# First shift computed in column groups, with the input requested and normed ahead of it

**Profiler page.** One profiled execution on the slowest core, in us unless ns is written; L12 is line 12 of the kernel. 1 busy time (PEld: TensorE's weight loads), 2 busy tenths in 40 slices (PEclk: granted clock), 3 DMA queues, 4 the chain that ended last, 5 costly groups with the idle time before them and its releaser, 6 DMA issues.

```text
span 453.2 us, 6538 instructions; the slowest of 8 cores (445.2 to 453.2 us)
## 1 busy us (share of the span) xinstructions
PE 418.9 (92%) x1992; PEld 315.4 (70%) x1992; DVE 322.6 (71%) x544; ACT 220.9 (49%) x331; POOL 20.6 (5%) x44
## 2 busy tenths in 40 slices
PE   4968999999999999999997998889988899999993
PEld 1335978677877687763497998765466788878882
DVE  2238865777775977765569999986679988768853
ACT  2076652434343433355733395562585555656631
POOL 1000000000000000000050250100000000000000
PEclk9995899999999999999898887768888888888887
DMA  7999999699999999999055995822989699999101
GB/s 204 301 358 334 338 345 331 197 317 336 349 336 330 343 283 323 338 349 310 4 153 199 294 332 233 256 116 103 314 289 315 176 323 350 347 346 348 63 0 46
DMA packets 16968, 120.39 MB, mean 266 GB/s; under 512 B 1891, under 2 KB 2019, under 8 KB 2468
## 3 DMA queue, kind: packets, MB, share of 16 engines
q1 hardware_dynamic: 16934, 119.97, 79.3%
HBM read 119.44 MB, written 0.52 MB: 265 GB/s over the span
## 4 chain that ended last, share of the span: by engine, by line
PE 71%; DVE 11%; issue 6%; DMA 5%; ACT 5%; DVEq 0%; ACTq 0%; SPq 0%
PE pgu L1166 16%; PE py L1225 9%; PE pgu L1164 7%; PE ph L1141 5%; PE ph L1237 5%; PE pgu L1308 4%; PE pgu L1313 4%; PE pgu L1309 4%; DVE w_lo L669 4%; DMA x_own_sb<-x_own 3%; PE py L1202 3%; PE py L1203 3%; PE py L1204 3%; DVE raw L684 2%; DMA raw<-ada 1%
## 5 line engine op out<-in xcount | busy, mean ns | idle before, releaser
L1166 PE MATMUL pgu<-h,w_hi 128*128 128x384 f32 (+1 forms) x464 | 150.5, 392 | 4.8 <-DVE gs L995 3.3
L669 DVE TENSOR_TENSOR w_lo<-raw,w_hi 128x2048 fp32r<-128x2048 f32 x64 | 145.3, 2284 | 13.4 <-ACT w_hi L423 13.4
L423 ACT ACTIVATE w_hi<-raw 128x2048 fp32r<-128x2048 f32 (+1 forms) x68 | 124.8, 1854 | 0.2 <-DMA raw<-w_in 0.2
L1164 PE MATMUL pgu<-h,w_lo 128*128 128x192 f32 (+1 forms) x406 | 106.2, 262 | 0.1
L1166 PEld LDWEIGHTS pgu<-h,w_hi 128*128 128x128 f32 x464 | 90.5, 200 | 11.1 <-issue 11.1
L1164 PEld LDWEIGHTS pgu<-h,w_lo 128*128 128x128 f32 x406 | 82.5, 203 | 0.5 <-issue 0.5
L684 DVE SCALAR_TENSOR_TENSOR raw<-raw,silu_c 128x1024 f32<-128x1024 f32 x52 | 62.7, 1220 | 11.7 <-DMA raw<-ada 11.7
L1141 PE MATMUL ph<-raw,silu_col 128*1 128x256 f32 x160 | 42.2, 427 | 6.1 <-DMA raw<-ada 6.1
L1225 PE MATMUL py<-raw,hf_buf 128*128 128x512 f32 x88 | 42.3, 605 | 0.0
L1308 PE MATMUL pgu<-w_hi,h 128*128 128x512 f32 x88 | 39.5, 449 | 2.1 <-DVE w_lo L669 1.2
L1141 PEld LDWEIGHTS ph<-raw,silu_col 128*1 128x1 f32 x160 | 14.1, 91 | 34.6 <-issue 23.8
(11 more groups left out here) (198 smaller groups left out, 484.2 us busy)
## 6 DMA issues: line engine op xcount, KB each, us to landing
raw<-ada SPq DMA_DIRECT2D x36, 1024.0 KB, 11.1
raw<-gu SPq DMA_DIRECT2D x22, 1024.0 KB, 15.7
raw<-dn SPq DMA_DIRECT2D x22, 1024.0 KB, 13.0
raw<-g SPq DMA_DIRECT2D x22, 1024.0 KB, 14.4
raw<-w_in SPq DMA_DIRECT2D x7, 1024.0 KB, 12.7
raw<-w_out SPq DMA_DIRECT2D x4, 1024.0 KB, 13.7
x_own_sb<-x_own SPq DMA_DIRECT2D x1, 512.0 KB, 15.8
y<-x_own_sb SPq DMA_DIRECT2D x2, 256.0 KB, 2.1
```

The costliest lines, as they stand in the source:

```text
L423: act_fn(split_of(b)[0][:, first:end], src[:, first:end], ACT.Copy).then_inc(hi_r, 1)
L669: TTo(lo, raw_at(b)[0], hi.bitcast(F32), ALU.subtract).then_inc(lo_r, 1)
L1164: mm(to, wlo[:, w], h_hi, start=False, stop=False)
L1166: last = mm(at, whi[:, w], h_k, start=k == 0, stop=k == KT - 1)
```

**Timings so far.**

- median of 3 runs: 454.2 us (452.76 to 454.52)
- profiled execution, its own time: 454.7 us
- its slowest core, which the profile shows (core 6): span 453.2 us
- spans of the 8 cores: 445.2 to 453.2 us
- TensorE busy with products: 418.9 us, 92%
- VectorE, ScalarE, GpSimd busy: 322.6, 220.9, 20.6 us
- moved by DMA: 120.39 MB, 266 GB/s on average
- mean granted TensorE clock, core 6: 0.876 of full speed

**Reference program.**

```python
mod = (silu(c) @ ada_w + ada_b).reshape(B, 9, 1, D)       # c: one vector, D = 1024

def sublayer(x, i, fn):
    shift, scale, gate = mod[:, 3*i], mod[:, 3*i + 1], mod[:, 3*i + 2]
    h = rms_norm(x, norm_pre[i]) * (1.0 + scale) + shift
    return x + RES_WEIGHTS[i] * gate * rms_norm(fn(h), norm_post[i])

x = sublayer(x, 0, lambda h: swiglu(h, ffn1_w_gate, ffn1_w_up, ffn1_w_down))
x = sublayer(x, 1, lambda h: token_mixer(h, ...))          # convolution and attention heads
x = sublayer(x, 2, lambda h: swiglu(h, ffn2_w_gate, ffn2_w_up, ffn2_w_down))
```

**Modification.** SyncE asks for x right behind the two small inputs, where it stood behind four blocks, and the first blocks of the stream change places: scale and shift blocks alternate, and the last shift block comes ninth. The shift is worked out block by block, 256 features at a time: eight products, whose stationary operand is 32 columns wide (`silu_pad`, one column of silu and 31 of zeros), go to four groups of 32 output rows, two to a group; ScalarE copies the 128 x 256 result, and two products with a column of ones add the groups and give two columns. The transposes stand ahead of most of that, in other banks. Unit 0 of the first FFN is cut into chunks of two input tiles, placed between the products of the shift; scale and shift are finished 256 features at a time.

```diff
--- before.py
+++ after.py
@@ -120,7 +120,7 @@
        ("in", 6), ("out", 0), ("out", 1), ADA2[4], ("out", 2), ADA2[5], ("out", 3), ("g2", 0, 0), ADA2[6], ADA2[7],
        *GATE_2[:ROW_BLOCKS[8]], ("g2", 0, 1), ("row", 2)]
 
-STREAM = [ADA0[n] for n in (0, 1, 4, 2, 3, 5, 6)] + [("gu", 0), ADA0[7], ("gu", 1)]
+STREAM = [ADA0[n] for n in (0, 4, 1, 5, 2, 6)] + [("gu", 0), ADA0[7], ADA0[3], ("gu", 1)]
 for unit in range(NF):
     STREAM += unit_down(unit) + unit_blocks(0, unit) + ADA1[unit]
 STREAM += MIX
@@ -174,8 +174,9 @@
         gate_b = sb("gate_b", [P, D])
         pT = xn
         silu_c = sb("silu_c", [P, D])
-        silu_col, tanh_col = sb("silu_col", [P, KT]), sb("tanh_col", [P, KT])
-        c_row = x_halo[0:1, :]
+        silu_pad, tanh_col = sb("silu_pad", [P, KT, 32]), sb("tanh_col", [P, KT])
+        silu_col = silu_pad[:, :, 0]
+        c_row = gate_b[0:1, :]
         gB, uB = sb("gB", [P, TOK[0]]), sb("uB", [P, TOK[0]])
         gs, us = sb("gs", [P, TOK[0]]), sb("us", [P, TOK[0]])
         th, sg, a_f = sb("th", [P, 2 * P]), sb("sg", [P, 2 * P]), sb("a_f", [P, 2 * P])
@@ -237,7 +238,7 @@
         s_view = sbuf_s[:, :].rearrange("p (i k) -> p i k", i=NH)
 
         gate_buf = (ybuf, gate_b, x_halo)
-        mod_row = xn[0:1, :]
+        first_row = xn[:, 0:2 * PAIR].rearrange("p (i n) -> p i n", i=2)
 
 
         raw_in = [sem(f"raw_in{i}") for i in range(RAW)]
@@ -305,6 +306,17 @@
             n = AT[b]
             return raw[:, n % RAW, :], raw_in[n % RAW], 16 * (n // RAW + 1)
 
+        def first_at(n):
+
+            at = 512 * (n % 2)
+            return ph[:, at:at + PAIR], ph[:, at + PAIR:at + PAIR + 2]
+
+        def t_bank(s, jj):
+
+            if s == 0 and jj >= 2:
+                return py[:, (jj - 2) * 512:(jj - 1) * 512]
+            return bank(jj if s else jj + 2)
+
         def used(b):
 
             if b[0] == "gu":
@@ -328,7 +340,7 @@
 
         def mods_at(m, j=KT - 1):
 
-            return m + 1 + (m > 1 or m == 1 and j >= KT // 2)
+            return m + 7 if m > 1 else (3, 4, 6, 8)[j // 2]
 
         def wait_split(eng, b):
 
@@ -341,6 +353,8 @@
         def _(sp):
             sp.dma_start(c_row[:, :], c_d).then_inc(c_in, 16)
             sp.dma_start(cols[:, :], cols_d).then_inc(cols_in, 16)
+            sp.dma_start(x_own[:, :], x_own_d).then_inc(x_in, 16)
+            sp.dma_start(x_halo[0:HALO, :], x_halo_d).then_inc(xh_in, 16)
             sources = {"ada": lambda b: ada_d[b[1]], "row": lambda b: rows_d[b[1] - 1], "gu": lambda b: gu_d[b[1]], "g2": lambda b: g2_d[b[1], b[2]],
                        "dn": lambda b: dn_d[b[1]][b[2]], "in": lambda b: in_d[b[1]], "out": lambda b: out_d[b[1]]}
             for n, b in enumerate(STREAM):
@@ -361,10 +375,6 @@
                 if b[0] == "row":
                     dst = dst[0:1, :]
                 sp.dma_start(dst, sources[b[0]](b)).then_inc(landed, 16)
-                if n == 3:
-                    sp.wait_ge(c_mm, 1)
-                    sp.dma_start(x_own[:, :], x_own_d).then_inc(x_in, 16)
-                    sp.dma_start(x_halo[0:HALO, :], x_halo_d).then_inc(xh_in, 16)
             for n in range(2):
                 d = slice(n * D // 2, (n + 1) * D // 2)
                 sp.wait_ge(x1_r, 3 + n)
@@ -379,6 +389,7 @@
             pool.memset(ssq[:, :, :], 1.0)
             pool.memset(root[:, :, :], 1.0)
             pool.memset(eps_col[:, :], EPS)
+            pool.memset(silu_pad[:, :, :], 0.0)
             one(pool.memset(ident[:, :], 0.0))
             pool.affine_select(out=ident[:, :], in_=ident[:, :], compare_op=ALU.not_equal, fill=1.0,
                                base=0, pattern=[[-1, P]], channel_multiplier=1).then_inc(const_r, 1)
@@ -431,10 +442,12 @@
 
             loads = iter(range(8))
 
-            def modulation_row():
-
-                a.wait_ge(row_mm, ADA)
-                act_fn(mod_row, ph[0:1, :], ACT.Copy).then_inc(row_r, 1)
+            def first_copy(n):
+
+                a.wait_ge(row_mm, n + 1)
+                if n >= 2:
+                    a.wait_ge(col_mm, n - 1)
+                act_fn(first_row[:, n % 2, :], first_at(n)[0], ACT.Copy).then_inc(row_r, 1)
 
             def load_table(fn):
 
@@ -473,7 +486,7 @@
                     a.wait_ge(h_lo_r, n - 1)
                 for i in range(2):
                     j = 2 * jj + i
-                    last = act_fn(hf[:, n % 2, i * T:(i + 1) * T], bank(jj)[:, i * T:(i + 1) * T], ACT.Identity,
+                    last = act_fn(hf[:, n % 2, i * T:(i + 1) * T], t_bank(s, jj)[:, i * T:(i + 1) * T], ACT.Identity,
                                   bias=modcol[:, 3 * s, j:j + 1], scale=amul[:, s, j:j + 1])
                 one(last)
                 act_fn(h_view(s)[:, 2 * jj:2 * jj + 2, 0:T],
@@ -552,12 +565,16 @@
             act_fn(ybuf[:, :], pgu[:, 0:D], ACT.Tanh, scale=0.5).then_inc(thc_r, 1)
             pre_norm(0)
             first_hats()
-            modulation_row()
+            for n in range(2):
+                first_copy(n)
+            h_hi(0, 0)
+            first_copy(2)
+            h_hi(0, 1)
+            h_hi(0, 2)
             for half in range(2):
-                h_hi(0, half)
                 split_hi(HALVED[0], half * D, (half + 1) * D)
-            for jj in range(2, 4):
-                h_hi(0, jj)
+            first_copy(3)
+            h_hi(0, 3)
             for half in range(2):
                 split_hi(HALVED[1], half * D, (half + 1) * D)
             ffn1()
@@ -683,9 +700,7 @@
                 half = src[:, r * D:(r + 1) * D]
                 STT(half, half, 1.0, silu_c[:, :], ALU.mult, ALU.mult,
                     accum_out=modacc[:, m, j:j + 1]).then_inc(ada_used, 1)
-                if m == 1 and j % 4 == 3:
-                    modulation(m, j - 3, j + 1)
-                elif m not in (1, 7) and j == KT - 1:
+                if m not in (1, 7) and j == KT - 1:
                     modulation(m, 2 * ROW_BLOCKS.get(m, 0), KT)
 
             def adas(blocks):
@@ -697,14 +712,14 @@
 
                 s, part, at = m // 3, m % 3, slice(first, end)
                 if m == 0:
-                    dve.wait_ge(col_mm, 1)
+                    dve.wait_ge(col_mm, end // 2)
                 else:
                     dve.wait_ge(ada_used, 2 * (DVE_ADAS.index(("ada", ADA * m + (end - 1) // 2)) + 1))
 
                 def of(n):
                     return cols[:, n + first:n + end]
 
-                ins = STT(modcol[:, m, at], ph[:, at] if m == 0 else modacc[:, m, at], 0.5, of(ADAB + KT * m),
+                ins = STT(modcol[:, m, at], first_at(first // 2)[1] if m == 0 else modacc[:, m, at], 0.5, of(ADAB + KT * m),
                           ALU.mult, ALU.add)
                 if part == 1:
                     one(ins)
@@ -787,7 +802,7 @@
                     dve.wait_ge(h_lo_r, n - 1)
                 for i in range(2):
                     j = 2 * jj + i
-                    last = TS(hf[:, n % 2, i * T:(i + 1) * T], bank(jj)[:, i * T:(i + 1) * T],
+                    last = TS(hf[:, n % 2, i * T:(i + 1) * T], t_bank(s, jj)[:, i * T:(i + 1) * T],
                               amul[:, s, j:j + 1], modcol[:, 3 * s, j:j + 1], ALU.mult, ALU.add)
                 one(last)
                 input_at[n] = one.mark(nc.vector.tensor_copy(
@@ -934,23 +949,31 @@
 
 
             dve.wait_ge(thcol_r, 1)
+            dve.wait_ge(const_r, 1)
             STT(silu_col[:, :], tanh_col[:, :], 1.0, cols[:, CCOL:CCOL + KT], ALU.add, ALU.mult).then_inc(silucol_r, 1)
             constants()
             dve.wait_ge(thc_r, 1)
             STT(silu_c[:, :], ybuf[:, :], 1.0, pgu[:, 0:D], ALU.add, ALU.mult).then_inc(silu_r, 1)
             dve.wait_ge(silu_r, 1)
-            adas(ADA0[4:5])
             first_norms()
-            adas(ADA0[5:6])
-            modulation(0, 0, KT)
+            adas(ADA0[4:6])
+            for jj in range(2):
+                modulation(1, 2 * jj, 2 * jj + 2)
+            for jj in range(2):
+                modulation(0, 2 * jj, 2 * jj + 2)
+            h_lo(0, 0)
+            h_lo(0, 1)
             adas(ADA0[6:7])
-            h_lo(0, 0)
-            split_lo_half(HALVED[0], 0)
-            ada(ADA0[7], 0)
-            h_lo(0, 1)
-            ada(ADA0[7], 1)
-            split_lo_half(HALVED[0], 1)
-            h_input(0, 2)
+            modulation(1, 4, 6)
+            modulation(0, 4, 6)
+            h_lo(0, 2)
+            for half in range(2):
+                split_lo_half(HALVED[0], half)
+            adas(ADA0[7:8])
+            modulation(1, 6, 8)
+            modulation(0, 6, 8)
+            h_full(0, 3)
+            h_lo(0, 3)
             for half in range(2):
                 split_lo_half(HALVED[1], half)
             ffn1()
@@ -1116,8 +1139,6 @@
 
                 T = TOK[s]
                 pe.wait_ge(xhat_r, s + 1)
-                if s == 0:
-                    pe.wait_ge(silu_r, 1)
                 if s == 1:
                     pe.wait_ge(gb_r, 1)
```

(69 more changed lines are left out.)

**After the run.** The kernel now needs 2.3% less time.

| | before | after |
|---|---|---|
| median of 20 runs | 454.23 us (452.61 to 455.13) | 450.53 us (441.0 to 453.08) |
| ratio, without the slower executions | | 0.9773 (0.9747 to 0.98), that is 443.9 us |
| profiled execution, its own time | 454.7 us | 450.09 us |
| spans of its 8 cores | 445.2 to 453.2 us | 434.6 to 448.5 us |
| mean granted clock of its cores | 0.872 to 0.897 | 0.958 to 0.972 on six, 0.913 and 0.916 on two |

The ratio leaves out the executions of the changed kernel in which cores of one die ran at a lower clock than the others and took clearly longer; they take 447 to 453 us, and they are why its median lies above 443.9. Of the six that it keeps, three have no core under a mean clock of 0.95 (441.0 to 443.6 us), and three have two or four cores at 0.91 to 0.92 (444.2 to 445.0 us).

A forecast was written before the change was run, and what follows sets the result against it. The prediction took TensorE, busy without a gap from unit 1 on, to bound the kernel, and the weight stream to bound unit 1's start. Starting 4.9 us earlier, less half a microsecond lost later, gave 449.8 us, range 446.5 to 452.8.

The forecast's parts named there:

- half a microsecond is lost later: After the earlier start of unit 1: half a microsecond taken off for tight buffers and a warm clock that ends earlier.
- From unit 1 on all is as before, so an earlier start is an earlier end: From unit 1, about 50.2 us, TensorE is long busy without a gap; an earlier start ends earlier if weights keep up.
- The way to the other side that was named: Sparse TensorE work keeps half clock past units 1 and 2 (2 us each), column groups run serially (3.6 us): 456 us.
- The start gains 4.9 us: Unit 1 of the first FFN starts at about 45.3 us in place of 50.2, 4.9 us earlier.
- The stream bounds the start; the last block of the shift lands near 37 us: Before unit 1: the last shift block, ninth, 9.9 MB with x at 0.334 MB per us, lands near 37 us.
- Four column groups take 1 to 2 us, doubled at half clock: The last shift block's 8 products, in four column groups, cost 1 to 2 us, doubled at half clock, say 2.5.
- The clock is at half while the input is made, and that costs 1.2 to 2.3 us in the last tiles: Ahead of unit 1: clock at half from about 31 to 49.2 us; the last four up-tiles take 1.2 to 2.3 us.

**Why the prediction missed the size.**

The forecast was one sum: unit 1 of the first FFN begins 4.9 us earlier, half a microsecond is lost later, so 449.8 us. Measured: 0.9773 of the kernel before, 443.9 us. Two of its steps missed, in opposite directions: the start gave less than forecast, and a stage that the sum left alone gave far more.

**The main cause of the measured 10.3 us is TensorE's clock in the second half of the kernel, not the start.** In the profile of the kernel before every core was granted 0.81 for all or most of the second FFN, and the 20 runs beside it took as long as that execution; in the changed kernel's profile six of eight cores had 1.00 from 380 to 430 us. A core of each that began the first FFN's down products at the same 59.1 us differ by 11.0 us in span, of which the second FFN is 9.1 (115.8 against 106.7 us). Within the changed kernel's profile, too, a core at 0.79 takes 117.2 us for the second FFN and one at 1.00 takes 106.7. In later runs on one chip the kernel before took 444.2 to 444.5 us, some 10 us less than at first, while the changed kernel took 443.3 and 443.6, as it had at first in its executions without a core under a mean clock of 0.95 (441.0 to 443.6). In the later runs the change was worth 0.41% (0.2 to 0.63) and 0.22% (-0.03 to 0.47), that is 1.8 and 1.0 us, and the second FFN took 105.0 to 106.8 us whether the change was whole, in part or (with the column groups alone) nearly absent. So the size of the first gain is in the main that of the clock that the kernel before had. The medians of all 20 executions each, 454.23 and 450.53 us, lie 3.7 us apart, near the forecast 4.4; that is chance, as the changed kernel's are a mixture of executions with and without cores at the lower clock.

Step by step:

- *From unit 1 on all is as before, so an earlier start is an earlier end.* This is the step that failed. The first FFN did take 149 to 150 us in every profile, but the second FFN did not stay as it was: it took 106.7 us in place of 115.8. The page of before showed a clock of 0.6 to 0.8 in every slice from 238 us on, and the sum took it for a property of the kernel. It was a property of the conditions of that measurement: in 56 of 63 later executions the same kernel had mean clocks of 0.93 to 0.95 on all cores, where it had had 0.87 to 0.90. The way to the other side that was named looked at the clock only up to unit 2, and its parts (449.8 plus 4 and 3.6 us) give 457.4, not the 456 that it stated.
- *The start gains 4.9 us.* Mis-sized: unit 1 began 2.7 us earlier on the profiled core, and not at all on the core that began it last (50.8 us in both profiles). The time is the slowest core's, and in the later runs the change bought 1.0 to 1.8 us. Held back by 0.5 MB more of loads (1.55 us by the stream's rate), it lost 1.3 us and took 444.68 us, level with the kernel before.
- *The stream bounds the start; the last block of the shift lands near 37 us.* The landing was counted low: three blocks of 1.05 MB behind the one at 28.61 us give 38.0 at 0.334 MB per us. But it did not decide. The block's rows began at 40.3 us without a wait for the load, straight behind six tiles of unit 0 in TensorE's own order. These tiles began only at 36.85, after 8.1 us in which TensorE waited for the low half of the first weights on VectorE, and took 3.4 us at the lower level. The last input came at 46.0 us, not near 43. The binding thing was the order of work on VectorE, ScalarE and TensorE at that level, more than the stream.
- *Four column groups take 1 to 2 us, doubled at half clock.* Right: 1.94 us for eight products at the lower level and 1.07 at the full one, against 3.6 for eight of one column in a row at the full one, a quotient of 3.4. They are needed: the whole change with one-column products took 445.32 us, 0.33% more than the kernel before. They are nothing alone: 444.63 and 444.25 us. The Trainium skill, "TensorEngine Tiling (Array Packing)", section "Performance Considerations", gives a stationary operand of 32 columns a column tiling in four. The quotient of 3.4 in this case's traces agrees.
- *The clock is at half while the input is made, and that costs 1.2 to 2.3 us in the last tiles.* Right in kind, too small. With 45 unread products in TensorE's waits the level was full before unit 0 on all cores, unit 1 began at 46.2 us on the profiled core, and the kernel took 439.44 us, 0.9873 of the kernel before (0.9849 to 0.9896): some 4 us less than the change takes without them (443.3 and 443.6). Between the slowest cores of the two, the first down product came 3.6 us earlier (55.1 against 58.7 us). But three of its nine executions, of 446.5 to 449.1 us, had cores at a mean clock under 0.93. In the kernel before and in the changed one TensorE comes to unit 0 at the lower level, in the changed one after 8.1 us of waiting; there it leaves it at 43 to 45 us on six cores and at 50.3 and 51.5 us on two. One of these two began unit 0 only 0.3 us after the profiled core and unit 1 2.5 us after it (49.96 against 47.51 us), so 2.1 of the forecast 4.9 us went there.

What stays open: whether the change itself makes the clock of 0.81 rarer where it is common. In the first measurement all 20 runs of the kernel before took 452.6 to 455.1 us and six of 20 of the changed one 445 or less, which speaks for it; but it was not shown, nor by which part, as the kernel before did not take 454 us again. That TensorE's steady row products early in the kernel bring it is neither shown nor refuted: with them put back, the second FFN stayed at 105.6 to 106.7 us, but in runs in which the kernel before seldom showed 0.81 either (seven of 63 executions with a core under a mean clock of 0.93).

The Trainium skill, "TensorE: Matmul & The Clock Gate", section "Seeing it yourself", tells of a peak-current limit that takes a whole die to 13/16 of the clock once three of its cores run dense matmuls. The level agrees with the 0.81 of the rows. The rest does not: in the profile after the change two cores of one die have a mean clock of 0.913 and 0.916 and the other two 0.967 and 0.958, and all eight cores were granted 1.00 from 50 to 200 us, with TensorE busy throughout; here the measurement decides.

**What to carry to other kernels.**

Before a sum is taken from a profile, look at the granted clock of every long dense stage: one at 0.81 may be gone in the next measurement, and here it was worth 9 us, more than the edit. Compare two kernels stage by stage on cores with the same clock, and name the part of the gain that the edit can have made. When an edit takes work out of TensorE's wait ahead of a dense stage, price the tiles behind it at the lower level, and look at the slowest core, not at the mean one.

**What the hardware showed that was not expected.**

- The column of the granted clock can stand at 1.00 where TensorE runs at its lower level. From 30 to 40 us it says 1.00 in the changed kernel, and a product of 128x384 takes 0.57 us there, 0.36 later. In the kernel before the same product takes 0.57 us where the column says 0.58 (45 to 50 us), and 0.36 from 49.3 us on. Durations of like products are the better witness. The stretch, of core 4, and two products of core 6 before:

```profile
30.00:40.00 10.00, 3.15 (x12) 3.17 (x12) 7.62 (x14) 3.33 (x5) 0.00 (x0) 1.00 1.01 348
...
48.28 0.57 PE L1166 MATMUL pgu<-h,w_hi 128*128 128x384 f32 x1
...
49.28 0.36 PE L1166 MATMUL pgu<-h,w_hi 128*128 128x384 f32 x1
```

- Cores that do the same work reach the full level at different times, between 43 and 51.5 us in one execution, and the latest of them bear on the time of an eight-core kernel: the first down product starts at 55.8 to 60.0 us there, and at 55.8 to 58.7 in a later profile. With TensorE kept at work it was 54.7 to 55.8.
- A request of 64 rows held SyncE's queue for 11 us behind one of 127 rows, and with 1 MB more of loads the changed kernel took 472.95 us, 28.5 more than the kernel before; 0.5 MB in one request of 128 rows cost it 1.3 us.
